# Weight tiles issued from two queues: odd tiles from the 17th on by GpSimd, even ones by the sync engine

## The edit

GpSimd issues tiles 17, 19, ..., 87 (counted from 0) with plain `dma_start`, before its gathers, each when its slot is free; the sync engine issues tiles 0 to 16 and the even ones after that. The tiles that GpSimd issues signal `gathered`, and `wait_landed` counts, for each slot, the tiles so far that use the same semaphore.

```diff
+        def issued_by_pool(n):
+            return n >= SLOTS and n % 2 == 1
+
         def wait_landed(eng, n):
 
-            if n < WEIGHT_TILES:
-                eng.wait_ge(landed[slot(n)], 16 * (n // SLOTS + 1))
-            else:
-                eng.wait_ge(gathered[slot(n)], 16 * ((n - WEIGHT_TILES) // SLOTS + 1))
-
+            by_pool = issued_by_pool(n) or n >= WEIGHT_TILES
+            same = [m for m in range(slot(n), n + 1, SLOTS) if (issued_by_pool(m) or m >= WEIGHT_TILES) == by_pool]
+            eng.wait_ge((gathered if by_pool else landed)[slot(n)], 16 * len(same))
...
                 for n in range(WEIGHT_TILES):
+                    if issued_by_pool(n):
+                        continue
                     free_slot(sp, n)
                     sp.dma_start(ring[:, slot(n), :], weights[n]).then_inc(landed[slot(n)], 16)
...
+                for n in filter(issued_by_pool, range(WEIGHT_TILES)):
+                    free_slot(pool, n)
+                    pool.dma_start(ring[:, slot(n), :], weights[n]).then_inc(gathered[slot(n)], 16)
 
                 for g in range(2):
                     for k in range(TOPK):
```

## The program it belongs to

```python
xn = rmsnorm(x, norm_mix_g)                      # 256 tokens x 2048
cx, cb, cc, q, k, v, o, ig, fg = split(xn @ w_in)
mix = concat([short_conv(cx, cb, cc), mlstm(q, k, v, ig, fg, o)]) @ w_out
x = x + mix
xn2 = rmsnorm(x, norm_ffn_g)
# PEER: product-key choice of experts; each expert is one row of 2048 in expert_u and in expert_v
q = xn2 @ w_query                                # 8 heads x 256
idx, gate = top16(keys_1, keys_2, q)             # 16 experts for each token and head
act = gelu(einsum(xn2, expert_u[idx]))
x = x + sum(gate * act * expert_v[idx])
out = rmsnorm(x, norm_final_g)
```

## Baseline

| | us |
|---|---|
| median of 3 runs | 475.85 (475.34 to 477.23) |
| the profiled execution, its time | 474.13 |
| its span, slowest core (all: 468.1 to 472.4) | 472.4 |
| TensorE matmul busy | 251.9 (53%) |
| VectorE busy | 125.9 (27%) |
| GpSimd busy | 66.5 (14%) |
| chain that ended last: DMA | 42% |
| chain: the sync engine's issue of weight tiles | 33% |

### Profiler output for the unedited kernel

The page is one execution under the profiler, slowest core; times in us unless marked ns, Lnnn a source line. Parts: engine busy times, 40 slices in busy tenths (PEclk is TensorE's granted clock), DMA queues, the critical chain, the costliest instruction groups (busy, mean ns, idle before and its releaser), DMA issues.

```text
span 472.4 us, 4348 instructions; the slowest of 8 cores (468.1 to 472.4 us)
## 1 busy us (share of the span) xinstructions
PE 251.9 (53%) x1610; PEld 94.0 (20%) x1610; DVE 125.9 (27%) x246; ACT 32.8 (7%) x58; POOL 66.5 (14%) x73
## 2 busy tenths in 40 slices
PE   0599899757856656656665643200000007576573
PEld 0385363214622212000022311100000001000000
DVE  0323111001300000000020350689989970000001
ACT  2411210000010000200000010000010001000000
POOL 3000000000000000000000047014434435341000
PEclk9997998899965555555567665655555556667659
DMA  8999999999999999999999999999999999999981
GB/s 238 336 334 346 340 341 347 332 327 336 343 346 343 346 348 296 341 343 347 338 348 344 339 311 344 340 345 339 343 349 307 339 343 342 335 335 332 328 312 43
DMA packets 22636, 154.54 MB, mean 327 GB/s; under 512 B 3469, under 2 KB 3725, under 8 KB 3857
## 3 DMA queue, kind: packets, MB, share of 16 engines
q1 hardware_dynamic: 13104, 94.51, 59.3%
q0 software_dynamic: 9216, 59.31, 36.9%
q10 hardware_dynamic: 296, 0.45, 0.3%
HBM read 161.80 MB, written 0.26 MB: 343 GB/s over the span
## 4 chain that ended last, share of the span: by engine, by line
DMA 42%; SPq 34%; PE 9%; issue 9%; DVE 4%; ACT 1%; DVEq 0%; POOLq 0%; ACTq 0%
SPq L226 33%; DMA ring<-weights 16%; DMA ring<-expert_v,v_idx 15%; DMA ring<-expert_u,idx 8%; PE ps L314 3%; PE ps L281 2%; DMA x_nat<-x_window 2%; DVE xnT L760 1%; PE ps L304 1%; PE ps L446 1%; PE ps L321 0%; ACT x_nat L470 0%; PE ps L294 0%; PE ps L407 0%; PE ps L435 0%
## 5 line engine op out<-in xcount | busy, mean ns | idle before, releaser
L446 PE MATMUL ps<-ring,x_nat 128*32 128x512 f32 x256 | 52.2, 916 | 114.8 <-DMA ring<-expert_v,v_idx 114.7
L281 PE MATMUL ps<-ring,xnT 128*32 128x256 f32 (+1 forms) x512 | 72.3, 589 | 28.5 <-DMA ring<-weights 28.5
L253 POOL DMA_INDIRECT ring<-expert_u,idx x32 | 30.2, 942 | 306.4 <-DVE idx L724 263.5
L760 DVE SCALAR_TENSOR_TENSOR xnT<-ring,ps 128x2048 f32<-128x2048 f32 x32 | 71.1, 2283 | 3.6 <-DMA ring<-expert_u,idx 3.3
L407 PE MATMUL ps<-ring,mixT 128*32 128x512 f32 x128 | 30.7, 1050 | 18.4 <-DMA ring<-weights 18.4
L281 PEld LDWEIGHTS ps<-ring,xnT 128*32 128x32 f32 (+1 forms) x512 | 25.2, 147 | 75.5 <-issue 73.4
L446 PEld LDWEIGHTS ps<-ring,x_nat 128*32 128x32 f32 x256 | 7.4, 132 | 160.3 <-issue 160.3
L262 POOL DMA_INDIRECT ring<-expert_v,v_idx x32 | 31.6, 989 | 50.0 <-DVE xnT L760 26.3
L281 PE MATMUL ps<-ring,work 128*32 128x256 f32 x256 | 24.6, 533 | 20.5 <-DMA ring<-weights 20.5
L786 DVE TENSOR_TENSOR work<-ps,g_final 128x512 f32<-128x512 f32 x1 | 0.7, 693 | 76.2 <-ACT work L539 76.2
L281 PEld LDWEIGHTS ps<-ring,work 128*32 128x32 f32 x256 | 9.9, 143 | 35.2 <-issue 34.0
(11 more groups left out here) (164 smaller groups left out, 155.7 us busy)
## 6 DMA issues: line engine op xcount, KB each, us to landing
ring<-weights SPq DMA_DIRECT2D x88, 1024.0 KB, 33.7
x_nat<-x_window SPq DMA_DIRECT2D x2, 1024.0 KB, 9.1
ring<-expert_u,idx POOLq DMA_INDIRECT x32, 29.5
ring<-expert_v,v_idx POOLq DMA_INDIRECT x32, 37.3
smalls<-small ACTq DMA_DIRECT2D x1, 297.5 KB, 7.6
out<-work SPq DMA_DIRECT2D x1, 128.0 KB, 1.8
out<-work ACTq DMA_DIRECT2D x1, 128.0 KB, 1.9
sxT<-gains ACTq DMA_DIRECT2D x1, 18.0 KB
```

The source lines that it names most:

```text
L253: pool.indirect_dma_start(ring[:, slot(n), :], None, expert_u, bass.IndirectOffsetOnAxis(ap=idx[:, g, k:k + 1], axis=0))\
L281: last = nc.tensor.matmul(ps[g * rows_of:(g + 1) * rows_of, bank, 0:width], lhs(k, g), w[:, kk * 1024 + g * width:kk * 1024 + (g + 1) * wi ...
L446: last = nc.tensor.matmul(ps[b * OWN:(b + 1) * OWN, 4, :], spread[:, g, k, :], v[:, b * BLOCK:(b + 1) * BLOCK], start=False, stop=g == 1 a ...
L760: nc.vector.scalar_tensor_tensor(out=products[k % 2], in0=u, scalar=1.0, in1=x_rep, op0=ALU.mult, op1=ALU.mult, accum_out=dots[:, g, k:k + ...
```

## Timing with the edit

The kernel now needs 2.2% more time.

| | before | after |
|---|---|---|
| median, us | 475.68 (4 runs) | 486.12 (485.51 to 486.31, 4 runs) |
| ratio | | 1.0217, 95% interval 1.0199 to 1.0235 |
| span of the slowest core, us | 472.4 | 484.0 |
| spans of all cores, us | 468.1 to 472.4 | 477.1 to 484.0 |

A forecast was written before the change was run, and what follows sets the result against it. The prediction took the kernel to be bound by its transfers, from the first weight tile to the last gathered expert row. Bytes 0, rate 0 and issue 0 summed to no change: 475.5 us, range 470 to 482.

The forecast's parts named there:

- What bounds the kernel: First weight tile to last gathered expert row: bound by transfers, DMA engines full at some 340 GB/s after the first slice, except the last two.
- Rate and issue: Weight tiles and gathers: rate 0, software queue on the whole at the weights' rate; issue 0, as it waits for queue drain.
- tiles that land out of order keep the engines as full, since sixteen slots stay in use: Weight tiles split over two queues: landing out of order leaves the DMA engines as full; no size of its own.
- but what they gain the gathers lose: Query1 tiles and gathers: query1 may land a few us sooner, gathers queued behind the odd tiles lose that again.
- The way to slower that was named: Moved tiles and as many beside them, 75 MB: 323 GB/s against 342, about 484 us; slower by over 0.5% had 0.25.

## Review

### Why the prediction was wrong

The kernel took 486.12 us where 475.68 was measured before (ratio 1.0217); forecast was no change, 475.5 us, with 482 as the upper bound.

**The main cause.** With two queues, GpSimd's odd tiles overtook the sync engine's even ones. VectorE chooses the first expert rows, and so the first addresses to gather, from the product of the eight query0 tiles. The last eight weight tiles, query1, were the only transfers that could run during that choice. Four of them had moved ahead of query0, so query0 came late, and too little was left to cover the choice. The DMA engines stood idle, about 4 MB or 11.8 us of transfers on the slowest core, and all the gathers behind that point moved back. It was shown from three sides (the kernel before took 474.94 us beside these runs): with only the four odd query1 tiles back on the sync engine the kernel took 475.92 us; with only those four moved it took 483.51; and with all 36 moved but those four issued after query0 was used, 476.53.

**What bounds the kernel: right, and not followed to its end.** The forecast read from the page that the DMA engines were full in every slice, so that only bytes, rate and idle time count. That is how the loss came about too: between 250 and 300 us their busy share was 0.79 where it had been 0.99.

**Rate and issue: right.** The forecast put the software queue at the rate of the hardware queue. The weights came at 336 to 342 GB/s in the four 50 us stretches after, 335 to 344 before, and with all 71 tiles from the 17th on issued by GpSimd the kernel took 474.81 us against 474.94. The forecast also gave nothing for shorter issues, as the sync engine's only waited for its queue to drain. They did fall, from a median of 2490 ns to 328, and the kernel gained nothing; GpSimd's 36 issues took 527 ns each, where 940 had been put down, on an engine that was idle. The Trainium skill, "DMA: Bandwidth & Descriptors", section "Rules for kernel authors", says that spreading DMAs over issuing engines doesn't help bandwidth and only saves issue time. The rates here agree.

**The step that failed: "tiles that land out of order keep the engines as full, since sixteen slots stay in use", and query1's tiles may land sooner "but what they gain the gathers lose".** By these two the forecast put the new order of landing at nothing. Sixteen slots stay in use only while there is something that may be issued into them. That held until the last weight: TensorE ran some 16 us late over most of the kernel, and the DMA engines stayed full. ScalarE's use of a mid-kernel result shows it, before and after (start in us):

```profile
L510 ACT ACTIVATE q_sb<-work x1: 416/416/416, 140.3 to 140.3; 128x256 f32<-128x256 f32 x1
```

```profile
L517 ACT ACTIVATE q_sb<-work x1: 416/416/416, 156.8 to 156.8; 128x256 f32<-128x256 f32 x1
```

With only the four odd query1 tiles put back that use still came at 153.9 us on the slowest core, 13.6 us late, and the kernel was within some 0.25% of before. So the lateness cost next to nothing there; it costs where the next transfer depends on what was computed, at the gathers. There ScalarE takes over the finished query0 (its first start in the row; the second is query1), before and after:

```profile
L528 ACT ACTIVATE q_sb<-ps x2: 384/384/384, 264.5 to 296.0; 128x256 f32<-128x256 f32 x2
```

```profile
L535 ACT ACTIVATE q_sb<-ps x2: 365/374/383, 281.4 to 298.0; 128x256 f32<-128x256 f32 x2
```

From there to the first gather's issue it takes 12 us in both (264.5 to 276.9, 281.4 to 293.0). What the queues still held for these 12 us is what the change spent. From the handing over to 300 us the sync engine's queue (q1; packets, MB, share) moved the last of the weights, before (264.5 to 300) and after (281.4 to 300):

```profile
q1 hardware_dynamic: 925, 6.66, 56.3%
```

```profile
q1 hardware_dynamic: 213, 1.48, 21.9%
```

Before, 6.66 MB of weights were left when query0 was handed over, 19.8 us at 336 GB/s, and they covered the 12 us. After, 1.48 MB were left, 4.4 us: the transfers thinned out from 284.5 us and were at zero from 289 to 295, and the first gathered bytes came between 2 and 3 us after the first gather's issue. The 12 us, and these 2 to 3, less the 4.4 leave some 10 us without transfers, nearly the whole loss. With the four odd tiles back on the sync engine 5.60 MB were left (16.7 us), and nothing stopped, although query0 was 3.5 us late; with only those four moved 1.88 MB were left (5.6 us), and the hole was there. So the gathers did not just lose what query1 gained; they could not start.

**How far out of order.** The forecast did not ask how unequal the two queues would be. They moved the same bytes (4.62 and 4.57 MB between 235 and 262 us), but the sync engine's held 7.4 tiles in flight and GpSimd's 3.2. So an odd tile passed some four even ones, by these medians: the last two tiles of query0 were used at 278.09 us, where before the last was used at 262.43, 15.7 us or five tiles later. Most of this is the four odd query1 tiles. On one and the same core (1) query0 was handed over at 264.7 us before, at 281.4 with all 36 tiles moved, at 268.8 with those four back and at 277.1 with those four alone: 12.4 us by the four and 4.1 by the other 32, together nearly the 16.7. The Trainium skill, "DMA: Bandwidth & Descriptors", section "Queues, rings and completion order", says that a DMA engine takes turns between the queues that have work for it. The equal bytes agree.

**The way to slower that was named** was another: the gathers' poorer rate with two queues at once, 484 us. Its size came close to the measured time by accident: that was to come from weights at 323 GB/s, and they came at 336 to 342. With only the four query1 tiles back on the sync engine 32 tiles stayed moved and both queues were active up to the end of query0; that kernel took 475.92 us, which refutes the rate as the cause. What that kernel still lost is 0.25% (ratio 1.0025, 1.0007 to 1.0044); where that last 1 us goes wasn't settled.

### What to carry to other kernels

When the transfers are the bound, ask of each point where the next transfer needs a computed address: which tile completes that computation, and how many us of independent transfers are queued behind it? Here splitting one in-order stream over two queues let the shorter queue's tiles pass the longer one's, and most of that reserve went with them (19.8 us before, 4.4 after). Deliver what the dependence waits for in order, in one queue, and keep the tiles that cover it behind it: with all tiles from the 17th on in one queue, GpSimd's, the kernel took 474.81 us against 474.94.

### What the runs showed of the hardware

The software queue carried plain 1 MB tiles as fast as the hardware queue: with 71 of them in it the rate was 335 to 342 GB/s in the four 50 us stretches from 50 us on, and the kernel took 474.81 us against 474.94. Its issues also didn't wait: in that run each was over in a median 527 ns, while a tile landed a median 41.9 us after its issue, an estimated 13 tiles of 3.1 us in flight; before, the sync engine's issue took a median 2490 ns with an estimated eleven in flight (33.5 us at 3.1). Two queues that both held weights moved the same bytes, 4.62 and 4.57 MB in 27 us. A tile that GpSimd issued into its otherwise empty queue, with only four tiles moved, landed after a median 11.6 us, while those of the sync engine's long queue took 34.0 us in the same run.
